# Extra TensorE products in the waits of a decoder-layer kernel, and another order of work at three stage ends

**Profile.** One profiled execution on the slowest core, in us unless ns is written; L12 is line 12 of the kernel. 1 busy time (PEld: TensorE's weight loads), 2 busy tenths in 40 slices (PEclk: granted clock), 3 DMA queues, 4 the chain that ended last, 5 costly groups with the idle time before them and its releaser, 6 DMA issues.

```text
span 1239.2 us, 22963 instructions; the slowest of 8 cores (1230.7 to 1239.4 us)
## 1 busy us (share of the span) xinstructions
PE 1070.1 (86%) x6504; PEld 482.4 (39%) x6504; DVE 894.3 (72%) x1343; ACT 866.5 (70%) x1373; POOL 350.1 (28%) x633
## 2 busy tenths in 40 slices
PE   2878887999996987899897977788999968999998
PEld 1442333444442442222264434443434423444444
DVE  6768888989998758777667646639775546788743
ACT  3667886999997569999864755687999585443300
POOL 3344333344445671000035165600000200222300
PEclk9989998999999998999998998989999989999999
DMA  8503321044456801000044361130000402766796
GB/s 222 156 23 83 85 70 35 20 117 115 131 150 169 156 17 40 2 1 1 7 85 118 122 192 62 55 136 1 1 1 2 134 3 60 208 196 193 217 312 226
DMA packets 158089, 121.53 MB, mean 98 GB/s; under 512 B 36496, under 2 KB 131856, under 8 KB 157712
## 3 DMA queue, kind: packets, MB, share of 16 engines
q1 hardware_dynamic: 141552, 90.18, 28.1%
q10 hardware_dynamic: 16416, 29.89, 7.1%
HBM read 87.34 MB, written 28.31 MB: 93 GB/s over the span
## 4 chain that ended last, share of the span: by engine, by line
PE 59%; ACT 11%; DVE 10%; issue 9%; DMA 4%; POOL 2%; SPq 1%; PEldq 1%; ACTq 1%; DVEq 0%; PEld 0%; POOLq 0%
PE bank L325 37%; PE bank L1084 8%; PE bank L1098 4%; ACT sb_keep L1010 3%; DMA sb_stg<-w_in 3%; PE bank L1107 2%; DVE sb_keep L1313 2%; PE bank L1276 2%; PE bank L1262 2%; PE bank L1109 1%; ACT sb_keep L1360 1%; PE bank L741 1%; DVE sb_bhss L1759 1%; POOL sb_wb L274 1%; DVE sb_rec L1035 1%
## 5 line engine op out<-in xcount | busy, mean ns | idle before, releaser
L325 PE MATMUL bank<-sb_wb,sb_hT 128*128 128x512 bf16 (+3 forms) x1024 | 201.5, 354 | 20.3 <-DVEq L80 7.0
L1414 DVE TENSOR_SCALAR_CACHE_REDUCE sb_keep<-sb_irow,sb_bmid 128x384 bf16<-128x384 f32 (+2 forms) x144 | 169.8, 1245 | 5.9 <-POOL sb_bmid L1377 4.4
L1010 ACT ACTIVATE sb_pT<-bank 128x1024 bf16<-128x1024 f32 (+1 forms) x160 | 149.0, 979 | 17.0 <-PE bank L1084 7.7
L325 PEld LDWEIGHTS bank<-sb_wb,sb_hT 128*128 128x128 bf16 x1024 | 94.3, 102 | 113.0 <-issue 40.0
L1010 ACT ACTIVATE sb_keep<-bank 128x1024 bf16<-128x1024 f32 (+1 forms) x144 | 131.5, 1006 | 4.8 <-PE bank L1084 4.7
L1021 DVE TENSOR_TENSOR sb_keep<-sb_keep,sb_maskT 128x1024 bf16<-128x1024 bf16 (+3 forms) x160 | 96.7, 632 | 35.8 <-ACT sb_keep L1010 35.8
L274 POOL TENSOR_TENSOR sb_wb<-sb_stg,sb_gk 128x1024 bf16<-128x1024 f32 (+1 forms) x42 | 79.8, 1904 | 89.2 <-DMA sb_stg<-w_in 48.4
L274 POOL TENSOR_TENSOR sb_wg<-sb_stg,sb_gk 128x1024 bf16<-128x1024 f32 x9 | 17.5, 1947 | 280.4 <-DMA sb_stg<-w_in 174.2
L1084 PE MATMUL bank<-sb_qbT,sb_kbT 96*128 96x512 bf16 (+3 forms) x320 | 86.8, 355 | 9.7 <-ACT sb_pT L1010 5.8
L1296 ACT ACTIVATE sb_keep<-bank 128x1024 bf16<-128x1024 f32 (+3 forms) x86 | 76.8, 917 | 22.3 <-PE bank L1262 20.9
L325 PE MATMUL bank<-sb_yT,sb_wbn 128*128 128x512 bf16 x384 | 88.7, 379 | 0.5 <-PEq L80 0.5
(11 more groups left out here) (263 smaller groups left out, 2120.6 us busy)
## 6 DMA issues: line engine op xcount, KB each, us to landing
sb_stg<-w_in SPq DMA_DIRECT2D x57, 512.0 KB, 5.3
sb_keep<-x SPq DMA_DIRECT2D x16, 512.0 KB, 5.7
ga<-sb_maskT SPq DMA_DIRECT2D x32, 256.0 KB, 3.9
out<-sb_oo ACTq DMA_DIRECT2D x32, 256.0 KB, 5.5
sb_hg<-ga ACTq DMA_DIRECT2D x29, 256.0 KB, 3.7
sb_hr<-gb ACTq DMA_DIRECT2D x25, 256.0 KB, 3.9
sb_stg<-w_br SPq DMA_DIRECT2D x24, 256.0 KB, 4.1
sb_wb<-x SPq DMA_DIRECT2D x17, 256.0 KB, 6.3
```

What stands on the lines that cost most here:

```text
L325: inst = pe.matmul(ps_ap, lhsT=lhs_of(kc), rhs=rhs_of(kc), start=(kc == 0), stop=(kc == kch - 1))
L1010: act.activation(out=pT[n % NP][:, :, lo:hi], in_=pairs[n % 2][:, :, lo:hi], func=AF.Exp, scale=float(scale)).then_inc(at_p.s, 1)
L1414: dve.tensor_scalar(out=jv[r][:, 0:(i + 1) * 128], in0=row(i), scalar1=mid[:, c:c + 1], scalar2=0.0, op0=ALU.is_ge, op1=ALU.add, accum_out ...
```

**Timings so far.**

| what | value |
|---|---|
| median of 3 runs | 1240.13 us (lowest 1237.6) |
| profiled execution: its time | 1241.12 us |
| profiled execution: span of the slowest core (core 7) | 1239.4 us |
| spans of the eight cores | 1230.7 to 1239.4 us |
| mean granted TensorE clock, by core | 0.959 to 0.968 |
| PE busy | 1070.1 us (86%) |
| DVE busy | 894.3 us (72%) |
| ACT busy | 866.5 us (70%) |
| POOL busy | 350.1 us (28%) |
| chain of waits, share of the span | PE 59%, ACT 11%, DVE 10%, issue 9%, DMA 4%, POOL 2% |

**Reference program.**

```python
h = rms_norm(x, g_norm[layer])
proj = h @ w_in[layer]
(q_a, k_a, v_a, q_i, k_i, w_i, z_a, c_q, c_kv, k_rope, z_b, q_m, z_m, gate_logits) = split(proj)
o_a = dsa_attention(rope(norm(q_a)), rope(norm(k_a)), v_a, rope(q_i), rope(k_i), w_i)   # top 256 keys of an indexer
q_b = rms_norm(c_q, g_cq) @ w_uq ;  k_nope, v_b = rms_norm(c_kv, g_ckv) @ w_ukv
o_b = causal_attention(rope(norm(q_b)), rope(norm(k_b)), v_b)
k_m, v_m = rms_norm(mem, g_mem) @ w_mem_kv ;  o_m = attention(norm(q_m), norm(k_m), v_m)
ys = stack([o_a * silu(z_a), o_b * silu(z_b), o_m * silu(z_m)])
branch = einsum('nbsw,nwd->bnsd', ys, w_branch)
merged = einsum('bsnd,nbsd->bsd', sigmoid(gate_logits), branch)
x = x + merged @ w_out[layer]
```

**Patch.** A helper `pe_busy` issues products of the identity with the first columns of `hT` into a bank that nobody reads at that time. It is called between a stage's drains and the barrier's wait, at the first steps of the attention stages and of the index scores, and ahead of certain waits inside the stages. In the latent-keys stage the loads are ordered `km`, `fw2`, `qm`, `vm`; a table of rotary factors comes later; and ACT's wait for the spilled gate rows moves behind its other work. In the latent stage ACT takes the last two tiles' copies, and DVE's three copies a tile become two. The last step of the index queries writes into two banks, and SP takes no part in the first stage's barrier.

```diff
-        def barrier():
-            for e in (pe, act, dve, pool, sp):
+        def barrier(meanwhile, ends):
+            for e in ends:
                 e.drain().then_inc(stage_end.s, 1)
-            stage_end.b += 5
+            stage_end.b += len(ends)
+            pe_busy(*meanwhile)
             for e in (pe, act, dve, pool, sp):
                 e.wait_ge(stage_end.s, stage_end.b)
+
+        def pe_busy(bank, count, width=512):
+            for _ in range(count):
+                pe.matmul(bank[:, 0:width], lhsT=identb[:, :], rhs=hT[:, 0, 0:width], start=True, stop=True, skip_group_check=True)
...
+                    if t == 1:
+                        wait_hT(pe, 1)
+                        pe_busy(pairs[1][:, 0, :], 14, 256)
...
+            def turn_bank(u, half):
+                return X[:, half, :] if u == N - 1 else pairs[1][:, 0, :]
...
+                        if u == N - 1:
+                            wait_tile(pe, 16)
+                            pe_busy(pairs[2][:, 0, :], 5)
...
                         if t == begun and turn_after is not None:
+                            pe.wait_ge(bank_out[0], bank_out[1])
+                            pe_busy(pairs[2][:, 0, :], 14)
                             pe.wait_ge(turn_after[0], turn_after[1])
...
+                        if turn_after is not None:
+                            if u == 0:
+                                pe_busy(pairs[2][:, 0, :], 24)
+                            elif u >= N - 2:
+                                pe_busy(X[(N - 3) % nx][:, 0, :], (5, 10)[u - N + 2])
...
# attention: begin_busy is 4 in A, 3 in B
+                    if n < LAG:
+                        pe_busy(pairs[3][:, 0, :], begin_busy)
...
# index scores
+                    if n == 0:
+                        pe_busy(pairs[3][:, 1, :], 3)
...
# latent stage
+                        if u == 15:
+                            pe_busy(pairs[0][:, 1, :], 6)
...
+                    if u in (14, 15):
+                        act.wait_ge(cx_tr.s, u + 1)
+                        turned_q, turned_k = turn_views(u)
+                        act.activation(out=cqT[:, :, u * 128:(u + 1) * 128], in_=turned_q, func=AF.Copy)
+                        act.activation(out=ckvT[:, :, u * 128:(u + 1) * 128], in_=turned_k, func=AF.Copy)
...
-                        dve.tensor_copy(out=cqT[:, :, u * 128:(u + 1) * 128], in_=turn_pair(u)[:, 0, 0:384].rearrange("p (b t) -> p b t", b=3))
-                        dve.tensor_copy(out=ckvT[:, 0, u * 128:(u + 1) * 128], in_=turn_pair(u)[:, 0, 384:512])
-                        dve.tensor_copy(out=ckvT[:, 1, u * 128:(u + 1) * 128], in_=turn_pair(u)[:, 1, 0:128]).then_inc(cx_out.s, 1)
+                        dve.tensor_copy(out=cqT[:, :, u * 128:(u + 1) * 128], in_=turned_q)
+                        dve.tensor_copy(out=ckvT[:, :, u * 128:(u + 1) * 128], in_=turned_k).then_inc(cx_out.s, 1)
...
# latent queries (not keys), and latent keys
+                            if u >= 14:
+                                pe_busy(banks[1], 6)
...
+                            if t == 1:
+                                pe_busy(banks[1], 4)
...
# gate rows of the latent stages: before ACT waits for their stores
+                yield 1.5
                 for k in range(3):
                     act.wait_ge(fl_spill[k].s, fl_sent[k])
...
# the latent-keys stage
-                    run(part(tables_stage([(CQB, SQB, 8, 16, G_QNB)]), 0.4, 0.5), ...
-                        part(load_stage(["km", "vm", "qm"], [(... fw2[k] ...) for k in range(3)])), ...
+                    run(part(tables_stage([(CQB, SQB, 8, 16, G_QNB)]), 0.7, 0.75), ...
+                        part(load_stage(["km"], [(... fw2[k] ...) for k in range(3)]), 0.0, 0.35), part(load_stage(["qm", "vm"]), 0.36, 1.0), ...
```

More of the change, by code:

```diff
@@ L104, in placed, with run @@
                 next(gen)
-        def run(*stages):
+        def run(*stages, meanwhile=(None, 0), ends=(pe, act, dve, pool, sp)):
             for name in ("sp", "pool", "pe", "act", "dve"):
@@ L111, in run @@
                 leave()
-            barrier()
+            barrier(meanwhile, ends)
         gk = sbt(es, "gk", [128, 27], F32)
@@ L588, in index_queries_stage @@
             X = pairs[0]
-            T = pairs[1][:, 0, :]
+            def turn_bank(u, half):
+                return X[:, half, :] if u == N - 1 else pairs[1][:, 0, :]
             def heads(ap):
@@ L613, in pe_queries @@
                             k = 2 * u + half
-                            if k >= 1:
+                            T = turn_bank(u, half)
+                            if k >= 1 and u < N - 1:
                                 pe.wait_ge(iq_out.s, k)
@@ L630, in act_queries @@
                         act.wait_ge(iq_tr.s, 2 * u + half + 1)
-                        act.activation(out=qiT[:, 2 * half:2 * half + 2, u * 256:(u + 1) * 256], in_=T.rearrange("p (b t) -> p b t", b=2), func=AF.Copy).then_inc(iq_out.s, 1)
+                        act.activation(out=qiT[:, 2 * half:2 * half + 2, u * 256:(u + 1) * 256], in_=turn_bank(u, half).rearrange("p (b t) -> p b t", b=2), func=AF.Copy).then_inc(iq_out.s, 1)
             def dve_queries():
@@ L699, in heads_memory, with heads_stage @@
                     ring(st, "lhss", [128, 2 * H], F32, 2), ring(st, "lhrs", [128, 2 * H], F32, 2), None, None, None)
-        def heads_stage(memory, items, X, srcT, H, d, rw, begun=0, square_after=None, out_after={}, turn_after=None):
+        def heads_stage(memory, items, X, srcT, H, d, rw, begun=0, square_after=None, out_after={}, turn_after=None, bank_out=None):
             N = 8 * len(items)
@@ L944, in build_program, with attention_stage @@
         NP = 6
-        def attention_stage(st, steps, pe_score_pass, pe_value_pass, span_of, scale, mask_of, yTn, crossed=False, dve_inverse=lambda step: False, y_there=None, memory=None):
+        def attention_stage(st, steps, pe_score_pass, pe_value_pass, span_of, scale, mask_of, yTn, crossed=False, dve_inverse=lambda step: False, y_there=None, memory=None, begin_busy=0):
             if memory is None:
@@ L1155, in build_program @@
                     part(first_weights_stage(pk), None, None), part(index_keys_stage(pk, CI, SI, kiT, wall[:], wabs, wsgn, eyes, sgn_x, sgn_y), None, None),
-                    part(index_queries_stage(pk, CI, SI, wabs, qiT), None, None))
+                    part(index_queries_stage(pk, CI, SI, wabs, qiT), None, None), meanwhile=(pairs[2][:, 0, :], 4), ends=(pe, act, dve, pool))
             TILES = list(range(2, NT))
@@ L1470, in build_program @@
             run(part(({"pool": pool_signs(), "pe": pe_index(), "act": act_rows_then_deviation(), "dve": dve_index()}, nothing)),
-                part(load_stage(["va", "za"], [(win_d[0:1024, C_G + dc * 128:C_G + (dc + 1) * 128], 8, 128, gw[:, dc], GK_NORM, gate_w if dc == 7 else None, None) for dc in range(8)]), 0.1, 0.95))
+                part(load_stage(["va", "za"], [(win_d[0:1024, C_G + dc * 128:C_G + (dc + 1) * 128], 8, 128, gw[:, dc], GK_NORM, gate_w if dc == 7 else None, None) for dc in range(8)]), 0.1, 0.95), meanwhile=(banks[0], 13))
             irow_b = irow_all[:].bitcast(BF16)
@@ L1502, in build_program @@
                 part(heads_stage(a_memory, [("ka", (CK, SK), kaT, GC_KA), ("qa", (CQ, SQ), qaT, GC_QA)], [pairs[0], pairs[1], pairs[3]], hT, 8, 64, 16, 2,
-                                 (ix_sel.s, sel_done(ROWS_TEMP)), {0: (ix_sel.s, sel_done(ROWS_KA)), 8: (ix_sel.s, 14)}, (vg_out.s, plain_out)), 2.0, 5.0),
+                                 (ix_sel.s, sel_done(ROWS_TEMP)), {0: (ix_sel.s, sel_done(ROWS_KA)), 8: (ix_sel.s, 14)}, (vg_out.s, plain_out), (vg_out.s, plain_out - 3)), 2.0, 5.0),
                 part(({"dve": dve_select([1.9] * 5 + [at(0.5)] * 2 + [at(1.5)] * 2 + [at(2.5)] * 2 + [at(3.5), at(4.5), at(5.5)])}, nothing), None, None),
@@ L1507, in build_program @@
                 part(half_tables_stage((at(4.5), at(5.5)), [(vg_out.s, plain_out)] + [(g_.s, plain_sent) for g_ in gate_spill], CQ, SQ, 0, 8, G_QNA), None, None),
-                part(({"sp": placed(cq_load[0]["sp"], (at(7.5), at(8.5), at(9.5))), "pool": placed(cq_load[0]["pool"], (at(9.5), at(11.5), at(13.5)))}, nothing), None, None))
+                part(({"sp": placed(cq_load[0]["sp"], (at(7.5), at(8.5), at(9.5))), "pool": placed(cq_load[0]["pool"], (at(9.5), at(11.5), at(13.5)))}, nothing), None, None),
+                meanwhile=(pairs[1][:, 0, :], 4))
             def mask_A(step):
@@ L1517, in build_program @@
             run(part(attention_stage(None, pair_steps, pair_scores(lambda h: qaT[(h % 2) * 64:(h % 2) * 64 + 64, h // 2, :], lambda h: kaT[(h % 2) * 64:(h % 2) * 64 + 64, h // 2, :]),
-                                     pair_values(vau), causal_span, 64 ** -0.5, mask_A, yT[0], memory=part_memory)),
-                part(load_stage(["ckv"])))
+                                     pair_values(vau), causal_span, 64 ** -0.5, mask_A, yT[0], memory=part_memory, begin_busy=4)),
```

(25 more changed lines are left out.)

**Predicted.** The prediction took the kernel to be bound, where the change acts, by PE's waits at stage ends and the half-speed clock they leave. Terms 11 + 11 + 2 = 24 us gave 1240 - 24 = 1216 us, range 1206 to 1230 us.

**Effect.** The kernel now needs 0.91% less time.

The forecast was 1216 us. Against the kernel before, the changed kernel takes 0.9909 of the time, 95% interval 0.988 to 0.9939: 1227.4 us by that ratio and before's median of 1238.65 us, a gain of 11 us where 24 were forecast. The time lies inside the forecast's range, but less than half of the gain came. (The median of all six runs, 1262.4 us, holds four in which the cores of one die ran at a lower clock; the two others took 1225.03 and 1229.65 us, and every ratio here compares only such runs, while the medians of the experiments are of all their runs.)

A forecast was written before the change was run, and what follows sets the result against it.

The forecast's parts named there:

- Two terms of 11 us: Latent-keys stage ending 11 us earlier by reordered loads, and 11 us from a faster PE clock after stage starts.
- 11 us for the order of the stage's end: Latent-keys stage: gate and query casts fill POOL's 24.72 us idle time, values' weights stay last; end 11 us earlier.
- 11 us for the clock: Stage starts: added products keep PE's clock up; 16 us in all, of which 11 us was counted.
- eight stage starts at about 2 us each: Half-speed clock after PE's waits at stage ends costs about 2 us per start, 16 us over eight.
- The start of the index scores, priced at up to 3.3 us: Start of the index scores: 6.60 us of products at a clock of 0.50 cost up to 3.3 us.
- The forecast doubted the search: Threshold search: DVE and ACT are as full as PE, one reason to count only 11 of 16 us.
- 2 us for DVE's copies and ACT's share: End of the latent stage: fewer DVE copies and ACT's share of them bring 2 us.
- The way to a slower kernel: Roughly 170 added products, some 37 us, outlast the waits and delay real ones: 1266 us; chance of over 2% slower 0.03.

**Why the prediction was right in direction and wrong in size.**

The main cause of the measured outcome: the change took 11 us off. Put in one after the other, the new order of the latent-keys stage took the kernel from 1238.9 to 1233.75 us, the handing over of the copies in the latent stage, the second bank of the last index queries and the shorter first barrier took it to 1231.3 us, and the added products to 1227.4 us: 5.2, 2.5 and about 4 us. But with all else in place, the old order took 1227.37 us, so the new order added last brings nothing measurable. Two terms of 11 us were too large. The new order put three loads of gate weights ahead of the memory values' weights, which then held up the end of the stage; and part of what the added products won on TensorE went into waits for POOL and for loads.

**What bounds the kernel there.** Right that PE's waits at stage ends and the clock behind them cost time. Missed: in the latent-keys stage the scarce thing was neither PE nor POOL but the loads of weights through two staging buffers, one piece of 512 KB about every 3.5 us. POOL's idle time of 24.72 us looked free; the loads that its casts need were not. The trace of the kernel before showed it: from 665 to 740 us, loads into the staging buffers have 27.8% of the chain of waits, more than PE's products with weights (22.9%).

**11 us for the order of the stage's end: this step failed.** It said that the new order would fill POOL's idle time with the casts of gate and query weights and leave the values' weights last, "at about the time they had before", so that the stage would end 11 us earlier. With the new order alone, the transposes behind the values' products, the last steps of the stage's memory branch, came at 736.8 us instead of 730.6 us. In the old order, two pieces of the values' weights lay in the staging buffers all through POOL's idle time and were cast as soon as PE freed the buffer, and the queries' and gate weights were loaded while PE, ACT and DVE worked on the values, some 16 us of products, squares, copies and transposes. In the new order those seven loads come first, and the same serial work (on the changed kernel's slowest core from the values' products at 725.28 us to the next stage's first products at 741.37 us) has no loads beside it. The tail of casts was exchanged for this tail of work, and the stage went from 73.8 us to 71.7 us. That the loads did it is shown from both sides, with kernels that copy three blocks inside SBUF in place of the three gate loads (and so compute other gates): the changed kernel then took 1219.1 us and its stage 66.3 instead of 72.8 us, and the kernel before took 1231.9 us and its stage 68.0 instead of 73.8 us. The forecast worked with the second of these, a tail that is removed; the change only moved it. And even the removed tail is worth 5.8 us in the stage, not 11.

**11 us for the clock: mis-sized, it is 4 to 6.** The forecast took eight stage starts at about 2 us each, less some for products too few to hold the clock. The granted clock did what was expected of it, from 0.965 and 0.962 to 0.987 and 0.989. Between the kernel without the products and the changed one it rose by 0.0215 in the mean of the dies, which is 26 us of full-speed time in 1227 us; 3.9 us of it reached the kernel's median time, and 5.6 us the median span of a core over all compared runs (1226.9 to 1221.3 us). The Trainium skill, "TensorE: Matmul & The Clock Gate", section "HAM oscillation — how this bites in real kernels", puts the cost of throttled time at half of that time. TensorE's own work agrees with it here (the eight products behind the latent-keys stage take 3.62 us at a granted clock of 0.50 and 1.89 us in the changed kernel). As a measure of the kernel's time it is several times too high, and the measured 4 to 6 us decide.

Where the rest went is seen in part. The start of the index scores, priced at up to 3.3 us, gave 0.6 us up to their last product. In the heads of branch A, PE at full speed waits for POOL, which is ready at 395.19 us with the products and at 396.04 us in a kernel without those of this branch; that kernel, with 1222.7 us, lost nothing. At attention A's first steps three groups of four added products, 0.97 us each, stood on the chain of waits. And in the latent keys the earlier start was given back to the loads: that stage is 1.8 us longer with the products than without. The time did come through in the search (2.4 us), in the latents (2.1 us) and from the latent queries to the end of attention B (3.0 us). The forecast doubted the search, because DVE and ACT are as busy there as PE; it is the stretch with one of the largest gains, and in the changed kernel PE's products with weights have 89.7% of the chain of waits between 205 and 385 us. In the traces of other cores PE's share there is smaller, so it is argued, not shown, that PE's pace decides the gain.

**2 us for DVE's copies and ACT's share.** Right in size: all that is neither order nor products brought 2.5 us (1231.3 us against 1233.75 us for the new order alone), 2.0 us by the median spans of the cores and 3.0 us in the traces. The second bank of the index queries and the shorter first barrier are in it too, and no run separates them.

**The way to a slower kernel.** The forecast gave a chance of 0.03 to 37 us of added products in the way of the real ones. They do take 37.7 us of PE, but PE's real products shrank by 21.6 us, and leaving all the added ones out made the kernel longer, not shorter.

What stays open: the parts don't add up. The new order brings 5.2 us alone (interval 2.8 to 10.4 us) but 2.1 us in its own stage, and nothing when added last. The two readings differ by no more than their intervals allow, and why they would differ isn't shown. In the traces, the kernel with the new order alone is 6.0 us shorter than the one before, but 1.5 us of that lie ahead of the stage and 2.5 us behind attention B, where the two kernels are the same: scatter of this size is in every difference between two executions.

**What to carry to other kernels.**

An engine's idle time is only free if what feeds it is free too: before moving casts into a wait, follow their loads, and ask which early-landed data will now land late. When a tail is moved rather than removed, look for the serial work behind whatever becomes last. A stage's chain of waits can show this before any run, as the loads' share did here. Extra products that keep TensorE's clock up can pay only where TensorE is what the stage waits for; in the latent-keys stage here, paced by loads, the clock recovered and the time didn't.

**What the runs showed of the hardware.**

The slow stretch of the clock can move instead of vanishing. In the changed kernel the clock was full at attention A's start, with the added products, until 468 us; then PE waited for DVE twice, 1.30 us until 468.18 and 1.19 us until 470.21 us, and around the second wait the clock fell. Windows of 4 us, changed kernel (busy PE, PE's loads, DVE, ACT, POOL, clock, DMA share, GB/s):

```profile
464.00:468.00 4.00, 2.67 (x28) 0.99 (x26) 3.13 (x4) 4.00 (x7) 2.02 (x2) 1.00 0.47 130
468.00:472.00 4.00, 2.61 (x20) 1.08 (x20) 3.90 (x6) 2.43 (x4) 2.03 (x2) 0.72 0.27 37
472.00:476.00 4.00, 3.72 (x26) 1.34 (x24) 3.90 (x9) 3.26 (x6) 0.54 (x1) 0.50 0.00 0
```

and the kernel before, where it had fallen some 10 us earlier and was back:

```profile
456.00:460.00 4.00, 0.61 (x8) 0.46 (x8) 1.56 (x3) 1.70 (x4) 2.38 (x5) 0.85 0.00 0
460.00:464.00 4.00, 2.05 (x14) 1.11 (x14) 0.00 (x0) 1.50 (x2) 0.25 (x1) 0.50 0.02 1
464.00:468.00 4.00, 2.71 (x14) 0.77 (x16) 2.27 (x5) 3.12 (x5) 0.98 (x1) 0.50 1.00 260
468.00:472.00 4.00, 2.72 (x26) 1.01 (x23) 4.00 (x4) 3.70 (x6) 3.00 (x2) 0.87 0.29 41
472.00:476.00 4.00, 3.44 (x38) 1.70 (x38) 3.90 (x9) 3.71 (x6) 0.61 (x1) 1.00 0.00 0
```

A stretch of 0.72 is a mixture of the two levels, 1.2 and 2.4 GHz, as the rows at 0.50 and 1.00 around it show. The Trainium skill, "TensorE: Matmul & The Clock Gate", section "Part 1: The HAM clock gate (the "warmup" mystery)", has these two as the states of an idle and of a busy TensorE. The traces agree on the two levels; in the row at 472 us, behind the two waits, TensorE was busy 3.72 of 4.00 us and still at the lower one.
